# Gate/up rows held eight neighbours to a partition, and plain token rows turned with a step of eight

**Profile.** The page is one execution under the profiler, slowest core; times in us unless marked ns, Lnnn a source line. Parts: engine busy times, 40 slices in busy tenths (PEclk is TensorE's granted clock), DMA queues, the critical chain, the costliest instruction groups (busy, mean ns, idle before and its releaser), DMA issues. The chain is left out here.

```text
span 2525.4 us, 24365 instructions
## 1 busy us (share of the span) xinstructions
PE 2429.3 (96%) x9204; PEld 1365.0 (54%) x9204; DVE 890.9 (35%) x1522; ACT 445.4 (18%) x716; POOL 800.1 (32%) x764
## 2 busy tenths in 40 slices
PE   6999999999999999999999999999999999999992
PEld 3444554344799544444444544456666666665662
DVE  5001563565533523323323362222222223222224
ACT  1000222434454100100100110001111111111112
POOL 3000110111253100000001115436676667766644
PEclk9999999999999999999999999999999999999996
DMA  6200003100000211011041231279999999999995
GB/s 244 101 33 33 34 34 105 42 9 17 1 1 26 92 50 50 25 50 50 25 160 74 107 115 50 84 254 351 340 345 346 347 346 348 346 347 346 348 341 177
DMA packets 168131, 391.21 MB, mean 155 GB/s; under 512 B 19882, under 2 KB 40410, under 8 KB 167248
## 3 DMA queue, kind: packets, MB, share of 16 engines
q1 hardware_dynamic: 135424, 300.64, 32.7%
q0 software_dynamic: 31584, 82.00, 12.5%
q10 hardware_dynamic: 1008, 7.02, 0.7%
HBM read 322.50 MB, written 67.11 MB: 154 GB/s over the span
## 5 line engine op out<-in xcount | busy, mean ns | idle before, releaser
L2364 POOL DMA_INDIRECT arena<-hp_scratch,arena x306 | 295.0, 964 | 225.5 <-issue 81.7
L1898 PE MATMUL banks<-arena 128*128 128x144 f32 (+7 forms) x2368 | 331.2, 301 | 9.6 <-DMA arena<-in_exp_w_gu 7.6
L1898 PEld LDWEIGHTS banks<-arena 128*128 128x128 f32 x2368 | 326.0, 192 | 16.2 <-DMA arena<-in_exp_w_gu 10.9
L1397 PE MATMUL banks<-arena 128*128 128x512 f32 x672 | 291.9, 594 | 1.3 <-PEq L738 1.3
L330 PE MATMUL banks<-arena 128*128 128x512 f32 x640 | 280.9, 596 | 4.6 <-DVE arena L1102 4.3
L1906 PE MATMUL banks<-arena 128*128 128x512 f32 (+1 forms) x528 | 237.3, 592 | 2.5 <-ACT arena L2065 1.6
L1397 PEld LDWEIGHTS banks<-arena 128*128 128x128 f32 x672 | 127.9, 190 | 163.1 <-issue 162.9
L282 POOL TENSOR_SCALAR arena<-arena 128x1 f32<-128x1 f32 x16 | 15.5, 969 | 605.4 <-DVE arena L273 605.4
L330 PEld LDWEIGHTS banks<-arena 128*128 128x128 f32 x640 | 120.1, 190 | 159.4 <-issue 149.6
L1939 PE MATMUL banks<-arena 128*128 128x512 f32 x432 | 191.6, 595 | 1.1 <-DMA arena<-in_exp_w_gu 0.8
L2379 POOL DMA_INDIRECT acc_scratch<-arena x99 | 153.6, 1552 | 64.2 <-DMA acc_scratch<-arena 40.7
(11 more groups left out here) (383 smaller groups left out, 2685.6 us busy)
## 6 DMA issues: line engine op xcount, KB each, us to landing
arena<-in_exp_w_gu SPq DMA_DIRECT2D x64, 2048.0 KB, 25.4
arena<-in_exp_w_down SPq DMA_DIRECT2D x64, 1024.0 KB, 26.1
arena<-in_w_in SPq DMA_DIRECT2D x10, 2048.0 KB, 9.3
arena<-in_w_in SPq DMA_DIRECT2D x12, 1024.0 KB, 5.3
arena<-in_w_branch SPq DMA_DIRECT2D x12, 512.0 KB, 6.4
hp_scratch<-arena SPq DMA_DIRECT2D x10, 512.0 KB, 2.8
acc_scratch<-arena SPq DMA_DIRECT2D x10, 512.0 KB, 3.8
arena<-hp_scratch,arena POOLq DMA_INDIRECT x306, 5.8
```

The lines of the kernel that those rows point to most:

```text
L1397: last = nc.tensor.matmul(PS[:, g % 4, :], lhs[:, k, :], rhs[:, k, :], start=(k == 0), stop=(k == 3))
L1898: last = nc.tensor.matmul(PS[:, bank + part, f * n:(f + 1) * n], weights[:, k, part * FF + f * P:part * FF + (f + 1) * P], x[:, k, 0:n], s ...
L2364: nc.gpsimd.indirect_dma_start(out=rows[0:n, :], out_offset=None, in_=table, in_offset=bass.IndirectOffsetOnAxis(ap=at, axis=0)).then_inc( ...
```

**Timings so far.**

| what | value |
|---|---|
| median of 3 runs | 2527.08 us (2526.02 to 2527.42) |
| the profiled execution's own time | 2527.53 us |
| its span in the profile | 2525.4 us |
| TensorE matmul busy | 2429.3 us, 96% of the span |
| VectorE busy | 890.9 us, 35% |
| ScalarE busy | 445.4 us, 18% |
| GpSimd busy | 800.1 us, 32% |
| granted TensorE clock, mean | 0.988 |
| VectorE's turn of 128x1024 in the expert loop | 62 of 1246 ns |
| mean DMA traffic over the span | 155 GB/s |

**Task.**

```python
def swiglu(x, w_gu, w_down):
    gate, up = jnp.split(x @ w_gu, 2, axis=-1)
    return (jax.nn.silu(gate) * up) @ w_down

def routed_experts(xt, eidx, gw, w_gu, w_down):
    # xt (1024,1024); eidx, gw (1024,8); w_gu (64,1024,512); w_down (64,256,1024)
    # assignments sorted by expert, each expert's rows evaluated with its own weights
    ...
    def block(acc, inp):
        tok, wt, ex = inp
        y = swiglu(x_pad[tok], w_gu[ex], w_down[ex])
        return acc.at[tok].add((y * wt[:, None]).astype(acc.dtype)), None
    ...

def reference(x, p, ...):
    h = layer_norm(x, ln_in_g, ln_in_b)
    mix = hybrid_mixer(h, ...)            # retention, gated DeltaNet and RG-LRU branches
    h = layer_norm(DN_ALPHA * h + mix, ln1_g, ln1_b)
    ffn = moe(h, router_w, router_b, exp_w_gu, exp_w_down, sh_w_gu, sh_w_down)  # top 8 of 64 experts + a shared one
    ple = jax.nn.sigmoid(h @ ple_w_g + ple_b_g) * (p @ ple_w_e)
    return layer_norm(DN_ALPHA * h + ffn + ple, ln2_g, ln2_b)
```

**Patch.** Row p*8+k of a gate/up matrix, instead of row k*128+p, now lies in partition p as its k-th piece, so that one partition reads eight neighbouring rows (16 KB in one run) where it read eight rows of 2 KB each. The contraction index k of the turned rows has to match: VectorE's source view takes every eighth column of a quarter row, and the spill's transposes on TensorE take every eighth column of a whole row. With that the gathers read the plain rows of `hx_scratch`; the permuted copy in `hp_scratch`, its buffers, its stores, its eight ScalarE copies and its waits go.

```diff
--- before.py
+++ after.py
@@ -186,7 +186,6 @@
         h_d = nc.dram_tensor("h_scratch", (P, NT, D), F32).ap()
 
         hx_d = nc.dram_tensor("hx_scratch", (SEQ + PADR, D), F32).ap()
-        hp_d = nc.dram_tensor("hp_scratch", (SEQ + PADR, D), F32).ap()
         gt_d = nc.dram_tensor("gt_scratch", (SEQ + PADR, NE), F32).ap()
         acc_d = nc.dram_tensor("acc_scratch", (SEQ + PADR, D), F32).ap()
         slot_d = nc.dram_tensor("slot_scratch", (NBLK * P, 1), F32).ap()
@@ -349,7 +348,6 @@
                 for i in range(2):
                     pads = slice(SEQ + i * P, SEQ + (i + 1) * P)
                     sp.dma_start(hx_d[pads, :], zero).then_inc(pads_in, 16)
-                    sp.dma_start(hp_d[pads, :], zero).then_inc(pads_in, 16)
                     sp.dma_start(acc_d[pads, :], zero).then_inc(pads_in, 16)
                     sp.dma_start(gt_d[pads, :], zero[:, 0:NE]).then_inc(pads_in, 16)
                 sp.wait_ge(a_zero, 2)
@@ -486,7 +484,7 @@
                     nc.scalar.activation(hT[:, 4 * j:4 * j + 4, t * P:(t + 1) * P],
                                          PS[:, 4 + i % 4, :].rearrange("p (c s) -> p c s", c=4), ACT.Copy).then_inc(a_hT, 1)
                 act.wait_ge(a_par, 32)
-                act.wait_ge(pads_in, 144)
+                act.wait_ge(pads_in, 112)
                 def lru_evacuate(job):
 
                     g, j = job // 8, job % 8
@@ -1544,9 +1542,6 @@
         we = carve(2 * D, R2).rearrange("p (f n) -> p f n", f=2)
         up = [carve(HALF, R2 + i * HALF) for i in range(2)]
 
-        hp = [carve(D, CONSTS["level"][0] + i * D) for i in range(2)]
-        assert CONSTS["level"][0] + 2 * D <= CONSTS["ranks"][0]
-
         wg = carve(KD * D, base).rearrange("p (j k n) -> p j k n", j=2, k=KD)
         take = lay(R3, R3_END)
         hid = take(2 * SEQ).rearrange("p (f s) -> p f s", f=2)
@@ -1590,7 +1585,6 @@
         e_par, e_lg, e_sc, e_chain, e_g, e_st, e_msk, e_tot, e_cnt, e_rank, e_cap, e_cols, e_rows, e_tab, e_pos = (
             sem("e_" + n) for n in ("par", "logits", "scores", "chain", "gates", "store", "mask", "totals", "count", "rank",
                                     "capacity", "cols", "rows", "tables", "pos"))
-        o_perm, o_sp = sem("o_perm"), [sem(f"o_store_perm{i}") for i in range(2)]
         e_slots = [sem(f"e_slots{i}") for i in range(2)]
         f_w, f_p, f_bg, f_wg, f_we = (sem("f_" + n) for n in ("w", "p", "bg", "wg", "we"))
         f_gu, f_sl, f_up, f_hid, f_dn, f_acc, f_tp, f_pT, f_pl, f_lg, f_sg, f_pr, f_chain, f_sl2, f_slq, f_stp, f_int = (
@@ -1610,8 +1604,8 @@
         n_neg, n_sum = (carve(NT, R2 + 2 * D + NT * 15 + i * NT) for i in range(2))
         ON_DVE = 2
         n_junk = [carve(D, hT_at + (2 + i) * D) for i in range(2)]
-        gu_v = a["exp_w_gu"].rearrange("e (k p) n -> e p k n", p=P)
-        hq_d = hp_d.rearrange("s (q c) -> (s q) c", q=4)
+        gu_v = a["exp_w_gu"].rearrange("e (p k) n -> e p k n", p=P)
+        hq_d = hx_d.rearrange("s (q c) -> (s q) c", q=4)
         dn_v = a["exp_w_down"].rearrange("e (f p) n -> e p f n", p=P)
 
         def v4(ap):
@@ -1672,20 +1666,12 @@
                 sp.dma_start(sh_gu, a["sh_w_gu"].rearrange("(k p) n -> p k n", p=P)).then_inc(f_w, 16)
                 sp.dma_start(sh_dn, a["sh_w_down"].rearrange("(f p) n -> p f n", p=P)).then_inc(f_w, 16)
 
-                def permuted_out(t):
-                    sp.wait_ge(o_perm, t + 1)
-                    sp.dma_start(hp_d[t * P:(t + 1) * P, :], hp[t % 2]).then_inc(o_sp[t % 2], 16)
-
-                for t in range(NT - 2):
-                    permuted_out(t)
                 sp.wait_ge(o_job, 2 * NT)
                 sp.dma_start(pt, a["p"].rearrange("(t p) n -> p t n", p=P)).then_inc(f_p, 16)
                 sp.dma_start(bg_row, row("ple_b_g", 0, D)).then_inc(f_bg, 16)
                 wg_v = a["ple_w_g"].rearrange("(k p) n -> p k n", p=P)
                 for j in range(2):
                     sp.dma_start(wg[:, j, :, :], wg_v[:, :, j * HALF:(j + 1) * HALF]).then_inc(f_wg, 16)
-                permuted_out(NT - 2)
-                permuted_out(NT - 1)
                 sp.wait_ge(o_n, NT)
                 sp.dma_start(hx_d[0:SEQ, :].rearrange("(t p) d -> p t d", p=P), h).then_inc(o_st, 16)
                 sp.wait_ge(e_g, 1)
@@ -1983,7 +1969,7 @@
                     pe.wait_ge(x_ya, chunks(NS - 2))
                     pe.wait_ge(x_yv, chunks(NS - 2))
                     for k in range(KD):
-                        last = nc.tensor.transpose(PS[:, k // 4, (k % 4) * P:(k % 4 + 1) * P], xg_spill[:, k * P:(k + 1) * P], ident)
+                        last = nc.tensor.transpose(PS[:, k // 4, (k % 4) * P:(k % 4 + 1) * P], xg_spill.rearrange("p (i k) -> p k i", k=KD)[:, k, :], ident)
                     last.then_inc(s_xt, 1)
                     pe.wait_ge(s_w, 32 * j + 32)
                     pe.wait_ge(s_xe, 2 * j + 2)
@@ -2005,12 +1991,6 @@
                     act.wait_ge(o_tp, i + 1)
                     nc.scalar.activation(hT[:, 4 * j:4 * j + 4, t * P:(t + 1) * P],
                                          PS[:, i % 2, :].rearrange("p (c s) -> p c s", c=4), ACT.Copy).then_inc(o_hT, 1)
-                    if j:
-                        act.wait_ge(o_n, t + 1)
-                        if t >= 2:
-                            act.wait_ge(o_sp[t % 2], 16 * (t // 2))
-                        nc.scalar.activation(hp[t % 2].rearrange("p (q c j) -> p q c j", q=4, c=QC),
-                                             h[:, t, :].rearrange("p (c q j) -> p q c j", q=4, c=QC), ACT.Copy).then_inc(o_perm, 1)
                 act.wait_ge(e_lg, NT)
                 nc.scalar.activation(sc, PS[:, 2, :], ACT.Sigmoid).then_inc(e_sc, 1)
                 for q in range(4):
@@ -2223,7 +2203,7 @@
 
                 def turn(rows, r, lo, n):
                     x = by_k(xT[r % 2], width(r))[:, :, lo:lo + 32 * n].rearrange("p c (g i) -> p g c i", i=32)
-                    src = rows[r % 2][:, 0:n * QD].rearrange("p (g c j) -> p g c j", g=n, j=32)
+                    src = rows[r % 2][:, 0:n * QD].rearrange("p (g j c) -> p g c j", g=n, j=32)
                     nc.vector.transpose(x, src).then_inc(x_xt, 1)
 
                 def rows_in(r):
@@ -2349,7 +2329,7 @@
                     pool.wait_ge(f_sl, q + 1)
                     pool.wait_ge(f_up, q + 1)
                     nc.gpsimd.tensor_tensor(hs, hs, up[q % 2], ALU.mult).then_inc(f_hid, 1)
-                pool.wait_ge(pads_in, 144)
+                pool.wait_ge(pads_in, 112)
                 pool.wait_ge(e_pos, 1)
                 for t in range(NT):
                     for k in range(TOPK):
@@ -2398,8 +2378,6 @@
                 pool.wait_ge(f_sl2, 32)
                 nc.gpsimd.tensor_copy(slot_q.rearrange("p (g q i) -> p g q i", g=4, q=4),
                                       slot_f.rearrange("p (g i) -> p g i", g=4).unsqueeze(2).broadcast_to([P, 4, 4, 32])).then_inc(f_slq, 1)
-                for i in range(2):
-                    pool.wait_ge(o_sp[i], 8 * NT)
                 pool.wait_ge(o_st, 16)
                 pool.wait_ge(e_st, 16)
                 pool.wait_ge(f_int, 1)
```

**Effect.** The kernel now needs 0.66% more time.

The changed kernel takes 2542.2 us (median of 9 runs, 2537.86 to 2548.12) beside 2525.72 us for the kernel before (10 runs on the same chip): a ratio of 1.0066, 95% interval 1.0056 to 1.0076. The profiled execution took 2541.04 us, its span is 2539.0 us. It is slower by about 16.5 us.

What follows compares the result with a forecast made beforehand. The prediction took TensorE to set the expert loop's pace, with weight DMA close to it and sometimes late. 2527.1 - 8.4 (weight waits) + 1 (spill transposes) = 2519.7; forecast 2520 us, range 2510 to 2545.

Steps and rivals of the forecast that it cites:

- the sum: Whole kernel: 2527.1 us, less 8.4 us of TensorE's weight waits, plus 1 us for the spill's transposes, gives 2519.7 us.
- TensorE's 8.4 us of waits for gate/up weights: Expert loop: TensorE's waits for these weights, 7.6 + 0.8 us, would mostly go as the DMA falls behind its 12.7 us a place.
- the change leaves all the rest of the loop alone: Expert loop, about 1,650 to 2,460 us: everything besides the weight waits is matmul work that stays the same.
- strongest way to slower: Expert loop: 16 KB packets lengthen 5.8 us gathers by some 5 us; 1 us stalls at 63 places, about 2590 us; slower 0.22.
- an expert's gate/up weights cost about 1 us less DMA time: Expert loop: 16 KB instead of 2 KB packets make 2 MB of weights about 1 us cheaper for each of 63 experts.
- VectorE's strided turn may take longer and that VectorE has room for it: Expert loop: the turn may exceed its 1.25 us, but VectorE is under a third busy; no term in the total.
- dropping the permuted copy is worth 0: Around 1,355 to 1,460 us: removing 4 MB of stores and eight ScalarE copies gains 0, as TensorE is busy anyhow.
- the strided transposes of the spill, the rows beyond a place's capacity, may cost about 1 us: The spill's transposes on TensorE, now strided, may add about 1 us.

Runs made afterwards that it cites:

- the kernel of 2518.7 us: The changed kernel with each gate/up matrix in two transfers of four neighbouring rows a partition, so packets of 8 KB; 2518.71 us, ratio 0.9968 to the kernel before.

**Why the prediction was wrong.**

The forecast was 2520 us, in a range of 2510 to 2545 us, with 0.58 for faster; the kernel takes 2542.2 us where it took 2525.72 us, slower by 0.66%. The time fell inside the range, but on the other side of the kernel before: the sum forecast a gain of 7.4 us and the measured change is a loss of 16.5 us.

**The main cause.** Weight packets of 16 KB delay the small transfers that share the DMA engines, and GpSimd's adds of results, which for each place (one expert's pass through the loop) wait until those of the places before have landed, become the chain that sets the pace of the expert loop. With 16 KB runs in the kernel before (VectorE's transposition, the turn, reads contiguous blocks; the permuted copy of the rows is kept) gathers of rows landed in 7.1 us instead of 5.8 and the kernel took 2543.6 us; with the whole change and a third result buffer it took 2539.1 us; and when the adds of odd places then went to a second table, which this kernel leaves out of its output, so that an add no longer waited for those of the place just before, 2519.3 us. TensorE's waits in the loop were 22 us with the chain and 8.4 us without it.

**That most of TensorE's 8.4 us of waits for gate/up weights would go: right.** No wait of TensorE that the profile lays to these weights is left. The gain that the forecast put on this exists, but with shorter packets: with each matrix in four transfers in packets of 4 KB, and the same strided turn, the kernel took 2515.3 us and TensorE waited for 2.0 us in the whole loop.

**The step that failed: that the change leaves all the rest of the loop alone.** The forecast called the rest matmul work that does not change; that other things in the loop follow the packets' length had no place in the sum. It put the delay of the gathers only into its strongest way to slower, at a 5 us longer gather and 1 us at each of 63 places, 2590 us, and into no term of its sum. There the direction was right and the size was not: gathers of rows went from 5.8 to 7.3 us, those of the gate table from 5.3 to 8.4 us, and TensorE's waits grew by 15.8 us, not 63. The way was another too. Late rows are the last link, but what made them late is GpSimd's order: gathers, then adds that wait for adds. The forecast left the adds out altogether. At the places where GpSimd waited for them, the next place's add went a median of 9.6 us after the last add before the change and 11.8 us after it; from a place's first add to the next place's first it was 10.2 and 13.0 us, beside about 12.7 us of matmul work in a place, an estimate from some 800 us of loop over 63 places. So the chain had slack before, and after the change none.

The Trainium skill's page "DMA: Bandwidth & Descriptors", section "Queues, rings and completion order", says that each DMA engine takes turns between its queues, a whole packet at a time. The landing times of the gathers of the gate table (the router's weights of the rows) agree with it from 4 KB upward: 5.3, 6.3 and 8.5 us with weight packets of 4, 8 and 16 KB; from 2 to 4 KB they do not move (5.3 us both). That the engines' turns are what delays them is argued from this and not shown by itself.

**That an expert's gate/up weights cost about 1 us less DMA time: mis-sized.** With the same 300.64 MB in queue 1, in the kernel before and in the one with 16 KB runs as the only change, its packets took 0.327 x 2525.4 x 16 = 13,213 engine-us with 2 KB runs and 0.314 x 2539.8 x 16 = 12,760 with 16 KB runs; the difference, over 16 engines and 63 experts, is 0.45 us. The estimate came from one 4 MB store with 32 KB runs, which goes the other way and had other neighbours.

**That VectorE's strided turn may take longer and that VectorE has room for it: right.** The 128x1024 turn went from 1.246 to 2.028 us, and with 2 KB packets and that turn the kernel took 2529.4 us, a ratio of 1.0009 (0.9999 to 1.0019). The Trainium skill's page "SBUF — State Buffer", section "Door 1: The DMA port swizzle (why `[64,N]` ≈ `[32,N]`)", has accesses pay when each falls into a new line of 16 bytes, which is four float32; a step of eight float32 does that at each element, and the longer turn agrees.

**That dropping the permuted copy is worth 0: right.** Without it the loop began at 1671.28 us, with it at 1671.09 us.

**That the strided transposes of the spill, the rows beyond a place's capacity, may cost about 1 us: not seen.** The eight of them took TensorE 1.04 us in the profile before and 1.04 us in the one after.

**What to carry to other kernels.**

When bulk loads and small indirect transfers share the DMA engines, the length of a bulk packet is a setting worth trying in between: here, with the same strided turn, 4 KB gave both sides what they needed (2515.3 us), 2 KB let weights come late (2529.4 us), 16 KB let gathers and adds come late (2542.2 us). The number of transfers for a matrix changed with the length (eight, four and one), and the two were not separated between 4 and 16 KB. Before a faster bulk load is booked as a gain, look for a chain of small transfers that wait for each other, and compare its full period with the time of the engine that sets the pace: here, at the places where GpSimd waited, 10 us with 2 KB, 11.6 us with 8 KB and 12.4 to 13.0 us in the three kernels with 16 KB and the chain, against about 12.7 us of matmul work. A long wait in a view is no cost by itself: VectorE waited for adds for 260 us in the kernel of 2518.7 us and for 226 us in that of 2542.2 us.

**What was not expected of the hardware.**

Packets of 4 KB moved more than those of 2 KB in a loop that keeps the DMA busy throughout: 355 beside 347 GB/s between 2,200 and 2,400 us, with the same turn and the same gathers; with 8 KB it was 358 GB/s. With 16 KB the rate was 344 GB/s, but there the loop was held by GpSimd's chain: with adds out of the chain it was 359 GB/s there, and 347 and 353 GB/s in the two windows of 200 us before. The number of transfers changed along with the packets.
